# Attention and the opening of the second FFN in a new order, with fewer low halves made by GpSimd

**Trace summary.** How to read it: one execution, slowest core, us unless ns; L and a number is a source line. 1 busy time by engine, 2 the same in 40 slices (tenths; PEclk the granted TensorE clock), 3 DMA queues, 4 the chain that set the end, 5 groups by cost and what they waited for, 6 DMA issues and landing times.

```text
span 699.3 us, 10885 instructions; the slowest of 8 cores (689.3 to 699.3 us)
## 1 busy us (share of the span) xinstructions
PE 672.8 (96%) x3416; PEld 547.8 (78%) x3416; DVE 461.2 (66%) x597; ACT 355.7 (51%) x517; POOL 171.4 (25%) x116
## 2 busy tenths in 40 slices
PE   7999999999999999999999999999998888999995
PEld 5687878888787778887677988999977667788884
DVE  4530377773731387767974778776775866988994
ACT  4641376545441466547433566544435674666660
POOL 0046530000245500003104000000028543444340
PEclk9999999999999999999999999999999997888887
DMA  8960379823540331248566996786636877999940
GB/s 254 284 201 31 122 125 149 214 95 121 154 148 30 121 121 61 91 150 257 186 201 175 263 300 214 246 254 212 190 90 174 230 232 208 311 343 330 322 171 30
DMA packets 35735, 129.54 MB, mean 185 GB/s; under 512 B 4080, under 2 KB 4288, under 8 KB 35680
## 3 DMA queue, kind: packets, MB, share of 16 engines
q1 hardware_dynamic: 32256, 116.73, 52.7%
q0 software_dynamic: 3008, 11.62, 9.2%
q10 hardware_dynamic: 416, 0.50, 0.3%
HBM read 124.50 MB, written 4.33 MB: 184 GB/s over the span
## 4 chain that ended last, share of the span: by engine, by line
PE 82%; DVE 7%; issue 4%; ACT 3%; DMA 2%; POOL 1%; DVEq 0%; SPq 0%; ACTq 0%; POOLq 0%
PE bank L579 16%; PE bank L580 15%; PE bank L581 15%; PE bank L1402 8%; PE bank L1505 5%; PE bank L1506 4%; PE bank L1507 4%; PE bank L1403 4%; DVE WL L550 3%; DMA raw<-in_weights 2%; PE bank L656 2%; PE bank L797 2%; ACT WH L541 1%; POOL WL L560 1%; PE bank L801 1%
## 5 line engine op out<-in xcount | busy, mean ns | idle before, releaser
L550 DVE TENSOR_TENSOR WL<-raw,WH 128x1024 fp32r<-128x1024 f32 x136 | 175.5, 1337 | 65.3 <-ACT WH L541 65.0
L541 ACT ACTIVATE WH<-raw 128x1024 fp32r<-128x1024 f32 x157 | 156.4, 1049 | 13.0 <-DMA raw<-in_weights 12.3
L579 PE MATMUL bank<-WH,XB 128*128 128x512 f32 (+1 forms) x264 | 110.6, 419 | 4.6 <-DVE WL L550 4.6
L580 PE MATMUL bank<-WL,XB 128*128 128x512 f32 (+1 forms) x264 | 107.8, 408 | 0.0
L581 PE MATMUL bank<-WH,XB 128*128 128x512 f32 (+1 forms) x264 | 107.7, 408 | 0.0
L579 PE MATMUL bank<-WH,XRH 128*128 128x512 f32 x224 | 90.3, 403 | 0.6 <-DVE WL L550 0.6
L550 DVE TENSOR_TENSOR XRL<-raw,XRH 128x1024 fp32r<-128x1024 f32 x28 | 35.8, 1285 | 80.8 <-ACT XRH L541 80.8
L580 PE MATMUL bank<-WL,XRH 128*128 128x512 f32 x224 | 88.8, 397 | 0.0
L581 PE MATMUL bank<-WH,XRL 128*128 128x512 f32 x224 | 88.8, 396 | 0.0
L1402 PE MATMUL bank<-XB,WH 128*128 128x416 f32 x288 | 87.3, 368 | 0.0
L1403 PE MATMUL bank<-XB,WL 128*128 128x208 f32 x288 | 74.3, 258 | 0.0
(11 more groups left out here) (225 smaller groups left out, 1079.3 us busy)
## 6 DMA issues: line engine op xcount, KB each, us to landing
raw<-in_weights SPq DMA_DIRECT2D x157, 512.0 KB, 6.2
raw<-in_hist SPq DMA_DIRECT2D x28, 512.0 KB, 4.7
bias_raw<-in_weights SPq DMA_DIRECT2D x15, 512.0 KB, 14.6
out_raw<-in_weights SPq DMA_DIRECT2D x8, 512.0 KB, 15.2
bias_scratch<-AO POOLq DMA_DIRECT2D x1, 3712.0 KB, 41.2
R<-in_weights SPq DMA_DIRECT2D x6, 512.0 KB, 13.5
side_raw<-in_weights SPq DMA_DIRECT2D x6, 512.0 KB, 13.7
gainB<-in_ln_gain POOLq DMA_DIRECT2D x4, 512.0 KB, 5.9
```

The source lines that it names most:

```text
L541: nc.scalar.activation(hi, raw_of(u), ACT.Copy).then_inc(hi_done, 1)
L550: nc.vector.tensor_tensor(lo, raw_of(u), hi.bitcast(F32), ALU.subtract)\
L579: nc.tensor.matmul(to, sh, wh, start=one, stop=False)
L580: nc.tensor.matmul(to, sh, wl, start=False, stop=False)
```

**Starting point.**

| what | value |
|---|---|
| time, median of 3 runs | 702.05 us |
| the profiled execution, its time | 702.16 us |
| its span (slowest core, 5) | 699.3 us |
| spans of the 8 cores | 689.3 to 699.3 us |
| mean granted clock of TensorE, core 5 / core 6 | 0.963 / 0.996 |
| TensorE matmul busy | 672.8 us (96%) |
| VectorE busy | 461.2 us (66%) |
| ScalarE busy | 355.7 us (51%) |
| GpSimd busy | 171.4 us (25%) |
| chain that ended last, TensorE's share | 82% |

**Task.**

```python
def swiglu(x, w_in, w_out):
    gate, up = jnp.split(x @ w_in, 2, axis=-1)
    return (jax.nn.silu(gate) * up) @ w_out

def sink_softmax(logits, sink):
    m = jnp.maximum(jnp.max(logits, axis=-1, keepdims=True), sink)
    p = jnp.exp(logits - m)
    return p / (jnp.sum(p, axis=-1, keepdims=True) + jnp.exp(sink - m))

def swa_sink_mixer(x, w_q, k_sh, v_sh, sinks, w_out, bias_meta, bias_band, band_mask):
    q = (x @ w_q).reshape(B, L, B_KV_HEADS, B_GROUP, B_HD) * (B_HD ** -0.5)
    ...
    lr = jnp.einsum('bnqkgd,bnskd->bnkgqs', qr, kb).astype(jnp.float32) + bias_band
    lr = jnp.where(band_mask, lr, -jnp.inf)
    orr = jnp.einsum('bnkgqs,bnskd->bnqkgd', sink_softmax(lr, sink).astype(vb.dtype), vb)
    ...
    return o @ w_out

# layer 1, the part of the program that the change touches
mix = swa_sink_mixer(h, w_q_b[j], k_sh, v_sh, sinks_b[j], w_out_b[j], bias_meta, bias_band, band_mask)
h = layer_norm(ALPHA * h + mix, ln_gain[layer, 0], ln_bias[layer, 0])
h = layer_norm(ALPHA * h + swiglu(h, w_ffn_in[layer], w_ffn_out[layer]), ln_gain[layer, 1], ln_bias[layer, 1])
```

**Modification.** Low halves: of the 66 units of the second FFN, GpSimd makes numbers 13 and 14, where it made 1, 2, 6 and every fourth from 15 on; one of the four units of the keys and values goes from GpSimd to VectorE. Two more raw places are open from the third unit of attention's output weights (before, from the sixth), as soon as the norm's rows are used rather than once the keys are done. Split points: six units are split on the queries' points instead of five, two instead of three after the second half of the queries, one more in the batches, and four instead of six at the norm. ScalarE, VectorE and TensorE do some pieces of attention in another order; the norm ahead of the second FFN is done by halves on VectorE, with the splits between them; and the first three steps of that FFN are written out with a new order of copies, products and splits. GpSimd gets waits for the rows it read, and its own steps in the new order.

```diff
--- before.py
+++ after.py
@@ -241,7 +241,7 @@
 
 
 
-RAW_STAGES = [(0, RAW), (UNIT_NO[WEIGHTS[N_MIXER]], RAW_EXTRA), (UNIT_NO[("ob", 1, 2)], RAW_SIDE),
+RAW_STAGES = [(0, RAW), (UNIT_NO[WEIGHTS[N_MIXER]], RAW_EXTRA), (UNIT_NO[("ob", 0, 1)], RAW_SIDE),
               (UNIT_NO[("in", 1, 1, 0)], RAW_BIAS), (UNIT_NO[("in", 1, 3, 0)], RAW_OUT)]
 RAW_FROM = [sum(more for _, more in RAW_STAGES[:n]) for n in range(len(RAW_STAGES) + 1)]
 
@@ -267,20 +267,22 @@
     return earlier[-1] if earlier else None
 
 
+POOL_SECOND = [0, 0, 0, 0, 0, 0, 0, 0, 0, 0, 0, 0, 0, 1, 1, 0]
+POOL_ATTENTION = [1, 1, 0, 1, 1, 1, 1, 1, 1, 1, 1, 1]
 POOL_FIRST = [0, 0, 0, 0, 1, 0, 0, 0, 1, 0, 0, 0, 0, 0, 0, 0, 0, 0, 1, 0, 0, 0, 0, 0, 0]
 
 
 def lo_on_gpsimd(u):
 
     if u[0] in ("kv", "ob"):
-        return True
+        return POOL_ATTENTION[u[1] if u[0] == "kv" else 4 + u[1] + 2 * u[2]] > 0
     first = WEIGHT_NO[u] - WEIGHT_NO[("oa", 0, 2)] if u[0] in ("oa", "in", "out") else -1
     if 0 <= first < len(POOL_FIRST):
         return POOL_FIRST[first] > 0
     if u[0] not in ("in", "out") or u[1] == 0:
         return False
     n = WEIGHT_NO[u] - WEIGHT_NO[("in", 1, 0, 0)]
-    return n in (1, 2, 6) or n >= 12 and n % 4 == 3
+    return n < len(POOL_SECOND) and POOL_SECOND[n] > 0
 
 
 
@@ -325,13 +327,13 @@
         points.append((("rows1", n), DONE[("out", 0, FG - 1, 1)], 1))
     after(("out", 0, FG - 1, 1), 1)
     for n in range(3):
-        points.append((("queries", n), DONE[("qb", 0)], [1, 4, 0][n]))
-    after(("qb", 1, 0), 3)
+        points.append((("queries", n), DONE[("qb", 0)], [1, 5, 0][n]))
+    after(("qb", 1, 0), 2)
     for b in range(BATCHES):
-        points.append((("batch", b), DONE[("values", 1)], [2, 0, 2, 1][b]))
+        points.append((("batch", b), DONE[("values", 1)], [2, 1, 2, 1][b]))
     for b in range(BATCHES - 1):
         after(("ob", 1, b), 0)
-    points.append((("norm", 2), DONE[("ob", 1, BATCHES - 2)], 6))
+    points.append((("norm", 2), DONE[("ob", 1, BATCHES - 2)], 4))
     after(("ob", 1, BATCHES - 1), 2)
     ffn(1, 3, 3)
     return points
@@ -501,7 +503,7 @@
                     sp.wait_ge(a_lg, BATCHES)
                 elif place >= RAW_FROM[2]:
 
-                    sp.wait_ge(gemm, DONE[("keys", 1)])
+                    sp.wait_ge(n_lo[1][1], 2)
                 elif place >= RAW_FROM[1]:
 
                     sp.wait_ge(h_tri, NG * HIST)
@@ -1601,10 +1603,19 @@
             else:
                 norm_scalar(act, norm, 0, ACC[0])
                 split_hi(act, ("ob", 1, BATCHES - 1))
-                for s, (j, t) in enumerate(steps):
-                    if s > 0:
-                        hidden(s - 1)
-                        split_hi(act, ("turn", layer, j, t))
+                split_hi(act, ("in", 1, 0, 0))
+                silu(0)
+                hidden(0)
+                silu(1)
+                split_hi(act, ("turn", 1, 1, 0))
+                split_hi(act, ("in", 1, 1, 0))
+                split_hi(act, ("turn", 1, 2, 0))
+                hidden(1)
+                silu(2)
+                split_hi(act, ("in", 1, 2, 0))
+                for s, (j, t) in enumerate(steps[3:], 3):
+                    hidden(s - 1)
+                    split_hi(act, ("turn", layer, j, t))
                     silu(s)
                     split_hi(act, ("in", layer, j, t))
                 hidden(len(steps) - 1)
@@ -1667,17 +1678,28 @@
                 split_lo(dve, ("first", 7))
                 hidden(3)
             else:
-                norm_stats(dve, norm, 0)
-                norm_rows(dve, norm, 0)
-                norm_split_vector(dve, norm, 0, ACC[0])
+                norm_half(dve, 2, 0, 0)
+                norm_half(dve, 2, 0, 1)
+                norm_total(dve, 2, 0)
+                norm_rows(dve, 2, 0)
+                norm_split_half(dve, 2, 0, ACC[0], 0)
                 split_lo(dve, ("norm", 2))
-                for s, (j, t) in enumerate(steps):
-                    if s > 0:
-                        hidden(s - 1)
-                        split_lo(dve, ("turn", layer, j, t))
+                norm_split_half(dve, 2, 0, ACC[0], 1)
+                split_lo(dve, ("ob", 1, BATCHES - 1))
+                product_of(0)
+                split_lo(dve, ("in", 1, 0, 0))
+                hidden(0)
+                split_lo(dve, ("turn", 1, 1, 0))
+                product_of(1)
+                split_lo(dve, ("in", 1, 1, 0))
+                hidden(1)
+                product_of(2)
+                split_lo(dve, ("turn", 1, 2, 0))
+                split_lo(dve, ("in", 1, 2, 0))
+                for s, (j, t) in enumerate(steps[3:], 3):
+                    hidden(s - 1)
+                    split_lo(dve, ("turn", layer, j, t))
                     product_of(s)
-                    if s == 0:
-                        split_lo(dve, ("ob", 1, BATCHES - 1))
                     split_lo(dve, ("in", layer, j, t))
                 hidden(len(steps) - 1)
             if layer == 0:
@@ -1831,8 +1853,8 @@
             scores(3)
             out_b(0, 0)
             out_b(0, 1)
+            out_b(1, 0)
             turn(2)
-            out_b(1, 0)
             attend(2)
             turn(3)
             out_b(1, 1)
@@ -1892,19 +1914,19 @@
             split_hi(act, ("queries", 0))
             queries()
             split_hi(act, ("queries", 1))
+            split_hi(act, ("queries", 2))
             queries_turned(0)
-            norm_scalar(act, 1, 1, ACC[1])
-            split_hi(act, ("queries", 2))
             act.wait_ge(a_bf, 16 * 5)
             for b in range(BATCHES):
                 m = sink_column(b)
             m.then_inc(a_snk, 1)
+            norm_scalar(act, 1, 1, ACC[1])
             values_of(0)
             keys(0)
             split_hi(act, ("qb", 1, 0))
             exps(0)
+            exps(1)
             keys(1)
-            exps(1)
             turned(0)
             queries_turned(1)
             values_of(1)
@@ -1919,8 +1941,8 @@
             split_hi(act, ("batch", 2))
             attended(2)
             turned(3)
+            nc.scalar.activation(set_row[0:1, 2:3], tiny[0:1, 0:1], ACT.Silu)
             attended(3)
-            nc.scalar.activation(set_row[0:1, 2:3], tiny[0:1, 0:1], ACT.Silu)
             split_hi(act, ("batch", 3))
             split_hi(act, ("ob", 1, 0))
             split_hi(act, ("ob", 1, 1))
@@ -1987,6 +2009,7 @@
             dve.wait_ge(a_sk, 1)
             dve.wait_ge(a_bfm, 2)
             logits(0)
+            split_lo(dve, ("qb", 1, 0))
             logits(1)
             over_total(0)
             dve.wait_ge(gemm, DONE[("qb", 1, 1)])
@@ -1996,14 +2019,16 @@
             turned(1)
             attended(0)
             logits(2)
+            split_lo(dve, ("batch", 0))
             attended(1)
+            split_lo(dve, ("batch", 1))
             logits(3)
             over_total(2)
             turned(2)
             over_total(3)
-            split_lo(dve, ("batch", 2))
             turned(3)
             attended(2)
+            split_lo(dve, ("batch", 2))
             attended(3)
             split_lo(dve, ("batch", 3))
             split_lo(dve, ("ob", 1, 0))
@@ -2039,24 +2064,27 @@
                 pool.dma_start(sinkB[:, :], over_rows("sinks", 0, BH)).then_inc(a_bf, 16)
                 pool.dma_start(far[:, :], A["far"]).then_inc(a_bf, 16)
 
+            def rows_ready(pool, i, t):
+
+                pool.wait_ge(n_y[i][t], 2)
+
+            def rows_second():
+                rows_used(2)
+                rows(3)
+
             def ffn_splits(layer):
                 if layer == 0:
                     rows_used(0)
                     rows(1)
-                for s, (j, t) in enumerate(STEPS[1]) if layer == 1 else []:
-                    if s > 0:
-                        split_pool(pool, ("turn", layer, j, t))
-                    if s == 1:
-                        rows_used(2)
-                        rows(3)
-                    split_pool(pool, ("in", layer, j, t))
                 if layer == 0:
                     for j in WIDE:
                         if j == 5:
                             bias_by_key()
                         if j == FG - 1:
                             norm_gpsimd(pool, 1, 0)
+                            rows_ready(pool, 1, 0)
                         split_pool(pool, ("wide", j))
+
 
             split_pool(pool, ("i", NG - 1, I_TILES[-1]))
             split_pool(pool, ("oa", 0, 0, 0))
@@ -2069,25 +2097,39 @@
             split_pool(pool, ("rows", 2))
             split_pool(pool, ("rows", 3))
             norm_gpsimd(pool, 0, 1)
+            rows_ready(pool, 0, 1)
             for n in range(8):
                 split_pool(pool, ("first", n))
             ffn_splits(0)
             split_pool(pool, ("out", 0, FG - 1, 1))
             split_pool(pool, ("queries", 0))
             norm_gpsimd(pool, 1, 1)
+            rows_ready(pool, 1, 1)
             split_pool(pool, ("queries", 1))
+            rows(2)
```

(27 more changed lines are left out.)

**Effect.** Faster: a run takes 1.2% less time than it did.

The changed kernel took 693.57 us against 701.88 us, medians of four runs each on one chip: a ratio of 0.9881, 95% interval 0.9865 to 0.9897, so 8.3 us less. One of the four before was slow, at 767.81 us, as some executions of any kernel on all 8 cores are; without it the median before is 701.70 us, and slow ones are left out of every median from here on.

A forecast was written before the change was run, and what follows sets the result against it. TensorE was taken as the bound, on core 5 by its granted clock of 0.81 in the second FFN; 702 less 2 for attention and 4 for the norm gave 696 us, range 688 to 703.

The forecast's parts named there:

- The norm: VectorE waits 2.6 us for the small power: Norm before the second FFN: without GpSimd's splits, 2.6 us of issue and perhaps 1.4 of a long pass go, 4 together.
- Attention, 2 us: Attention: VectorE on one keys' unit removes the first TensorE hole, reordered exponentials shorten another; 2 us in all.
- the second hole: Attention: TensorE's idle 1.44 us in 540 to 550, from which the exponentials' order should take something.
- The second FFN, some 100 us, is not moved: Second FFN: TensorE on core 5 stays clock-bound at a granted 0.81, so about 100 us of the span are not moved.
- a possibility of 10 us: Second FFN: if the shorter gap leaves the clock full, core 5 reaches core 6's pace, some 10 us sooner in all.
- GpSimd out of the FFN's splits relieves VectorE: Second FFN: VectorE is relieved even with more units, but core 5 gains nothing while its clock stays at 0.81.
- Splits between the halves of the norm may take a part back: Norm before the second FFN: splits between its two halves may take back part of the gain; no size given.
- The rival of 707 us: Norm and first products: four VectorE splits of some 1.3 us each stand ahead, nothing saved, giving 707 us; no separate chance.
- Sooner raw places: Loads: opening raw places sooner helps them, but no TensorE wait on core 5 names them; no size given.

**Why the prediction was right on the time, and where steps of it failed.**

The kernel became 8.3 us faster (ratio 0.9881, 0.9865 to 0.9897); the prediction had 6 us, 696 where 693.57 was measured. **The main cause is the norm ahead of the second FFN. Two passes of VectorE over its rows took 2.81 and 2.83 us beside GpSimd's splits and take 0.75 us each without them, and with that the norm went from 10.4 to 11.0 us down to 7.2 on every core. Attention gave 1.8 us more. The rest is the granted clock of 0.81 in the second FFN, which the new order of the opening keeps away, less what this order costs: 2.6 us on one chip.** There the kernel before took 702.77 us, the changed kernel with only the old order of the opening put back 696.85, and the changed kernel 694.24: 5.9 us without that order, and 2.6 more with it, for which the runs are near each other (695.76 to 697.14 against 692.13 to 696.75). On another chip, where the kernel before had only 16 of 104 cores at 0.81, the changed kernel with the old order of the opening took 692.02 us against 700.43, so the whole gain came without the new one. Two steps of the prediction failed, the first and the third below, and one part of the second.

1. *The norm: VectorE waits 2.6 us for the small power that GpSimd makes behind its own splits, and the pass behind it is long; 4 us together.* The size was right, the wait was not there, so that the size is partly luck. In the kernel before, GpSimd had been idle for 7.34 us when the power started; it was done before VectorE's pass ahead of it had ended, and the next one started as soon as in the changed kernel. What the chain of work names 2.61 us of issue was this next pass itself, 2.81 us long. The splits of GpSimd came behind the power, beside the two passes, and it was these that they slowed, both of them: 5.57 us instead of 1.41, so 4.2 us less, of which 3.2 to 3.8 reached TensorE. With units 1, 2 and 6 of the second FFN moved to VectorE in the kernel before and nothing else, the passes took 0.75 us each, the norm went down to 7.2 us and the time from 700.43 to 695.83 us. With the old assignment put back into the changed kernel one split stood beside them, and the first pass alone was long, 2.81 us and then 0.74. The Trainium skill, SBUF — State Buffer, "SBUF: two separate sides", says that VectorE and GpSimd share one pair of ports under an exclusive lock, so that an operation of VectorE with two inputs in SBUF and one of GpSimd that reads SBUF exclude each other, the second being blocked for the whole instruction of the first. The traces agree: on core 5 the two passes end 0.55 us behind the end of the split beside them, at 577.84 after 577.29 and at 580.59 after 580.04. And on core 6 in 590 to 670 us VectorE's split of a unit in `raw` took 1,822 ns on average before, with GpSimd splitting beside it, and 1,219 after.

2. *Attention, 2 us: a wait for GpSimd's low half of the keys' unit goes, and the order of the exponentials takes something off the second hole.* It went from 51.7 to 49.9 us. With the new assignment alone it took 50.7, so one unit of keys and values on VectorE gives 1.0 us and the order of the pieces 0.8. But the wait for the low half that was to go is still there, at 0.6 us instead of 0.7. The second hole shrank from 1.44 to 0.61 us.

3. *The second FFN, some 100 us, is not moved, since the slowest core stays at the granted 0.81.* This step failed. The FFN of the slowest core went from 109.9 to 104.8 us, and no core was at 0.81 in the eight runs of the changed kernel. The prediction saw that a core at the full clock would be sooner, but held the clock for a given and put that aside as a possibility of 10 us. It tied it to the shorter gap, too; with the same short gap and the old order of the opening, 20 of 32 cores were at 0.81. The Trainium skill, TensorE: Matmul & The Clock Gate, "Seeing it yourself", names a third state of the clock beside full and half, 13/16, set by a peak-current limiter once three cores of a die run dense matmuls. The value agrees with the traces, 0.8125; it takes a whole die there, while here it came on pairs of cores (0, 1, 6 and 7 of the kernel with the old opening, with 2 to 5 at full).

4. *GpSimd out of the FFN's splits relieves VectorE.* Its splits did get shorter, but no shorter FFN came of that. With the new assignment alone the kernel took 697.87 us, with the three early units alone 695.83, and with the old assignment put back into the changed kernel it took 694.75, where the norm went back to 9.3 to 10.8 us and the FFN took 100.5 to 105.0, as in the changed kernel (100.4 to 104.8). What holds the FFN at the full clock depends on the kernel: with the new assignment alone TensorE is idle for 7.9 to 10.1 us of it, and the chain runs from a load of 16 to 18 us to a copy, a split and the next load into the same place; in the changed kernel, with DMA at 1.00 too, TensorE is busy for 20.00 of 20.00 us in 620 to 640 us.

5. *Splits between the halves of the norm may take a part back.* They did: TensorE waits 2.1 us for the norm's second low half, and 2.7 us for an early step's hidden rows. Behind these waits the granted clock is at 0.50 for some 3 us on most cores, and for 7 us on the slowest core of the profiled run, which the prediction did not have. With the old order of the opening put back, cores at the full clock took a median of 100.3 us for the FFN, and in the changed kernel, on the same chip, 101.9: a price of some 1.5 us. By the cores it is the half clock's: those of the changed kernel without it took 100.4 and 101.6 us, one with two such stretches 103.4. The rival of 707 us, with four splits ahead of the norm's second half and nothing saved, did not come.

6. *Sooner raw places are named by no wait.* Right. With the places late again, the changed kernel took 692.21 us (ratio 0.9867), the same within the intervals.

What the 0.81 costs the whole kernel depends on the rest of it. In the kernel before it cost nothing that can be seen: on one chip six of its runs had no core there, median 700.36 us, and seven had some, median 700.43. With the three early units moved, runs without it took about 694 us (one of five 697.35) and runs with it about 698. The pieces don't add up: the new opening alone in the kernel before was no gain (1.0019, 0.9994 to 1.0045), as its norm stayed long, TensorE waited 5.2 us for hidden rows, and every core had stretches at 0.50.

What stays open is which part of the new opening keeps the clock up. With it in the kernel before, 4 of 64 cores were at 0.81, against 72 of 88 without it on the same chip; in three kernels that have it and the other changes, none of 128. TensorE pauses there for 2 to 3 us twice. A single pause is not enough: in the kernel before with the three early units moved and the raw places sooner, three cores paused for 1.8 to 2.0 us, fell to 0.50, and came back at 0.81. That two pauses are the cause is argued, not shown, since no run put them alone into the old order.

**What to carry to other kernels.**

Look at what GpSimd does beside the passes of VectorE that a chain waits for: two splits beside two passes of 0.75 us made each of them 2.8 us long and cost the norm 3 to 4 us on every core, and moving them was most of the gain. Look at the instructions themselves before an "issue" in the chain is read as a wait: here it was a slowed instruction that was running. Read the granted clock of each core before calling a stretch bound by TensorE; it was no property of the work, as another order of the same instructions had full clock, with waits and stretches at half clock that took back a part of what it gave. Count the gain of a change on the slowest core over several runs, since an order that is faster at the full clock (a median of 100.3 against 101.9 us of FFN) can be the slower kernel (696.85 against 694.24).

**What the runs showed of the hardware that was not expected.**

- The granted clock of 0.8125 sets in 4 to 19 us after the second FFN's first product and holds to its end, but for some 3 us at 0.50 on three cores of one run. TensorE's matmuls of 512 columns then take 433 ns in the records instead of 391 to 404. In the stages ahead, with TensorE as busy, no profiled run had it.
- It comes on pairs of cores, and chips differ: the kernel before had 16 of 104 cores at it on one chip and 72 of 88 on another, with medians of 700.43 and 702.77 us.
- Waits of TensorE of 2 to 3 us were followed on most cores, not on all, by 3 to 7 us at 0.50. In the profiled run of the changed kernel the waits are the same on all cores, and the slowest is the one with the longest stretches: 101.8 to 102.4 us of FFN with one such stretch at most and 103.2 to 104.8 with two.
- A pass of VectorE over 128x512 floats took 2.81 to 2.84 us beside a split of GpSimd and 0.75 us without one, on every core of the kernel before and of the changed one.
- The FFN of cores at the full clock was 8 to 10 us shorter than that of cores at 0.81 in one run of the kernel with the old opening (98.2 to 100.4 against 108.2 us). In the kernel before with the new assignment alone, where the loads hold it, it took 105.2 to 109.2 us without 0.81 (but with stretches at 0.50 on seven cores), as long as others at 0.81.
